# Starting three tiles of a projection block by block instead of two

## The chip, the cores and the metric

The kernel runs on one core of one Trainium2 chip. The metric is device time in microseconds (us) of one execution; lower is better. The core's engines run side by side and meet only through semaphores: TensorE (PE, matrix products; PEld is its loading of the stationary operand), VectorE (DVE), ScalarE (ACT), GpSimd (POOL), and SyncE (SP), whose queue issues most DMAs.

## What is computed

A decoder trunk of two layers over 512 positions of width 1024. Each layer is a mixer (layer 0: a convolution and a gated block side by side; layer 1: a short gated convolution) and a channel mixer that retrieves 16 of 16384 experts in each of 8 heads:

```python
def reference(x, c, ...):
    for l in range(DEPTH):
        sh1, sc1, g1, sh2, sc2, g2 = split(silu(c) @ mod_w[l] + mod_b[l])
        h = modulate(rms_norm(x, norm1_g[l]), sh1, sc1)
        y = conv_gmlp_mixer(h, ...) if l % 2 == 0 else short_conv_mixer(h, ...)
        x = x + g1 * y
        h = modulate(rms_norm(x, norm2_g[l]), sh2, sc2)
        x = x + g2 * peer(h, pk_wq[l], pk_subkeys[l], pk_u[l], pk_v[l])
    return rms_norm(x, final_g)

# conv_gmlp_mixer: z = h @ w_in (16 tiles); ...; cat(a, bout) @ w_out (8 tiles)
# short_conv_mixer: z = h @ w_in (24 tiles); y = gb * conv3(gc * xin); y @ w_out (8 tiles)
# peer: q = h @ wq (16 tiles); scores, top-k; expert products with u_tab and v_tab
```

## The kernel before

**Phases.** The order of the whole is written out by hand, one program for each engine. Six projections are matrix products of an operand `h` (1024 channels in 8 blocks of 128, by 512 positions) with a weight matrix: ev_in (16 tiles), ev_out (8) and q0 (16) in layer 0, od_in (24), od_out (8) and q1 (16) in layer 1. A tile is 128 output channels, its weights are 128x1024. After q0 and q1 come the scores, then 128 expert tiles (`experts`) and 128 value tiles (`accumulate`).

**Two parts of each number.** Every operand of PE is held as a high part and a low part, the rest that the high part leaves. For each block of a tile PE makes three products of 128x128 by 128x512: high weights with high operand, low weights with high operand, high weights with low operand. A tile has 24 products.

**Weights.** SP loads a tile into one of four slots of `w_raw` (L382). ACT makes the high part (`make_hi`, L639), POOL the low part (`make_lo`, L491). The two parts have two buffers each, `w_hi` and `w_lo`, used in turn, and one extra buffer, `w_hi_first` and `w_lo_first`, for tile 0 of a phase. So tile 2's parts can be made while tiles 0 and 1 are still to come, while tile 3's high part goes where tile 1's was: `make_hi` waits until tile 1 is done (`tile_done`). A slot of `w_raw` is loaded anew when both parts have been made.

**Banks.** Tiles 0 and 1 accumulate in banks 0 and 1 of PSUM, tile 2 in bank 3 (`THIRD_BANK`), all later tiles in banks 0 and 1 in turn. ACT empties a bank (`evacuate`, L647), and `step` follows this with the high part of the tile two ahead; for tile 0 nothing follows, as tile 2's high part is made by `make_third_hi` (in od_in the same is written out in a loop):

```python
def step(g, dst, func, **kw):
    evacuate(g // RING, g % RING, dst, func, bank_of(g), **kw)
    if g not in PAIRS:
        make_hi(g // RING, g % RING + 2)
```

**The operand.** At the start of a phase ACT writes the high part of the operand block by block (`hh_ready`; L669 behind a normalisation) and DVE the low part (`hl_ready`; L962, in ev_out L1396, in od_out L1455). `first_projections` takes tiles 0 and 1 together: for each block four products when the high part is there (L1526, L1527) and two when the low part is (L1530). Tile 2 and all after it are done whole by `project` (L1510 to L1512), which waits for both parts of its weights and for its bank.

**Where tile 2's parts are made.** `make_third_hi` stands on ACT ahead of the operand's blocks, except in od_out, where it stands ahead of the last block only:

```python
for c in range(1, KC):
    if c == KC - 1:
        make_third_hi("od_out")
    act.wait_ge(S["z_free"], c + 1)
    nc.scalar.activation(h_hi[:, c, :], y_c[:, c, :], ACT.Copy).then_inc(S["hh_ready"], 1)
```

On POOL the low parts of tiles 2 and 3 stand in `lo_behind_residual` (q0, q1) behind the operand's last block, and `lo_pair` holds tile 2's back in the same way in od_out.

**After tiles 0 and 1.** In ev_in DVE's gated product and convolution (`conv_taps`, L1357 to L1374) start when ACT has emptied both banks. In q0 and q1 the scores follow the last tile, in ev_out and od_out the residual and the next norm.

Of the kernel before, what the change touches and what calls it, by code (L numbers as in the profile page):

```python
# [31 lines left out]
P = 128  # L32
D = 1024
KC = D // P
T = 512
EPS = 1e-6
AC = 512 // P
# [34 lines left out]
RING = 4  # L72
# [71 lines left out]
def build(nc, stream, u_rows, mod_rows, x_in, c_in, cols_in, sk_in, ws_in, bs_in, out, act_dram, gate_dram, x_dram):  # L144
    with ExitStack() as ctx:
        def sb(name, shape, dt=F32):
            return ctx.enter_context(nc.sbuf_tensor(name, shape, dt))

        def sem(name):
            return ctx.enter_context(nc.semaphore(name))  # L150

        ps = [ctx.enter_context(nc.psum_tensor(f"bank{i}", [P, 512], F32)) for i in range(6)]
# [4 lines left out]
        h_hi = sb("h_hi", [P, KC, T], F32R)  # L157
        h_lo = sb("h_lo", [P, KC, T], F32R)
# [150 lines left out]
        S = {n: sem(n) for n in names}  # L309
# [21 lines left out]
        def first_of_phase(grp, s):  # L331

            return isinstance(grp, int) and grp * RING + s in PAIRS
# [5 lines left out]
        def place_of(grp, s):  # L339

            if isinstance(grp, int) and BASE["od_out"] < grp * RING + s < BASE["q1"]:
                return (s + 1) % 2
            return s % 2

        def hi_of(grp, s):
            return w_hi_first[:] if first_of_phase(grp, s) else w_hi[:, place_of(grp, s), :]

        def lo_of(grp, s):
            return w_lo_first[:] if first_of_phase(grp, s) else w_lo[:, place_of(grp, s), :]
# [1143 lines left out]
        def _(pe):  # L1493
            MM = nc.tensor.matmul

            def operands_ready(grp, s):
                pe.wait_ge(S["hi_ready"], grp * RING + s + 1)
                pe.wait_ge(S["lo_ready"], grp * RING + s + 1)

            def project(grp, s, banked=None):  # L1500

                operands_ready(grp, s)
                third = first_of_phase(grp, s - 2)
                if not third:
                    pe.wait_ge(S["evac"], banked - 1)
                o = ps[THIRD_BANK if third else s % 2][:]
                for k in range(KC):
                    hi = hi_of(grp, s)[:, k * P:(k + 1) * P]
                    lo = lo_of(grp, s)[:, k * P:(k + 1) * P]
                    MM(o, hi, h_hi[:, k, :], start=(k == 0), stop=False)  # L1510
                    MM(o, lo, h_hi[:, k, :], start=False, stop=False)  # L1511
                    ins = MM(o, hi, h_lo[:, k, :], start=False, stop=(k == KC - 1))  # L1512
                ins.then_inc(S["tile_done"], 1)

            def first_projections(grp, banked, operand, order=range(KC)):

                for s in range(2):
                    operands_ready(grp, s)
                if banked:
                    pe.wait_ge(S["evac"], banked)  # L1520
                for n, k in enumerate(order):
                    hi = [hi_of(grp, s)[:, k * P:(k + 1) * P] for s in range(2)]
                    lo = [lo_of(grp, s)[:, k * P:(k + 1) * P] for s in range(2)]
                    pe.wait_ge(S["hh_ready"], operand * KC + n + 1)
                    for s in range(2):
                        MM(ps[s][:], hi[s], h_hi[:, k, :], start=(n == 0), stop=False)  # L1526
                        MM(ps[s][:], lo[s], h_hi[:, k, :], start=False, stop=False)  # L1527
                    pe.wait_ge(S["hl_ready"], operand * KC + n + 1)
                    for s in range(2):
                        ins = MM(ps[s][:], hi[s], h_lo[:, k, :], start=False, stop=(n == KC - 1))  # L1530
                        if n == KC - 1:
                            ins.then_inc(S["tile_done"], 1)

            def projections(name, n, operand):
                g, b = BASE[name] // RING, EVAC[name]
                first_projections(g, b, operand)
                for s in range(2, RING):
                    project(g, s, b + s)
                with pe.Fori(1, n // RING) as i:
                    for s in range(RING):  # L1540
                        project(i + g, s, i * RING + (b + s))

            def projections_and_squares(name, operand, n, order=range(KC)):

                g, b = BASE[name] // RING, EVAC[name]
                first_projections(g, b, operand, order)
                for k in range(2, KC):
                    project(g + k // RING, k % RING, b + k)

                pe.wait_ge(S["sq_sum"], (RESIDUAL.index(n) + 1) * (KC - 3))  # L1550
                MM(ps[5][:], ones[:], sq[:, 0, :], start=True, stop=False)
                pe.wait_ge(S["sq_ready"], n * KC + KC - 1)
                MM(ps[5][:], ones[:], sq[:, KC - 2, :], start=False, stop=False)
                pe.wait_ge(S["sq_ready"], (n + 1) * KC)
                MM(ps[5][:], ones[:], sq[:, KC - 1, :], start=False, stop=True).then_inc(S["ssum"], 1)
                spread_busily(n)
# [21 lines left out]
            def spread_busily(n):  # L1578

                keep_busy(3)  # L1580
                spread_roots(ROOTS_BEFORE[n], 5)
                if n < 4:
                    keep_busy(1)
# [21 lines left out]

            def peer_pe(l):
                projections(f"q{l}", Q_TILES, 2 + 3 * l)

                for grp in range(TB * 4):
# [113 lines left out]
            for n in range(N_PE_MODS):  # L1723
                i = KC + PE_MODS.start + n
                pe.wait_ge(mod_a_ld[i % MOD_A_RING], 16 * (i // MOD_A_RING + 1))
                for k in range(KC):
                    ins = MM(ps[4][:, n:n + 1], mod_a_ring[:, i % MOD_A_RING, k * P:(k + 1) * P], c_col[:, k:k + 1],
                             start=(k == 0), stop=(k == KC - 1))
                ins.then_inc(S["shift_mm"], 1)
            first_projections(0, 0, 0)  # L1730
            for g in range(2, 3 * AC + 1):
                project(g // RING, g % RING, g)
            ln_sum(0, ln_bank[0], v_c, S["evac"], 2 * AC)
            project((3 * AC + 1) // RING, (3 * AC + 1) % RING, 3 * AC + 1)
# [6 lines left out]
            for n, tap in enumerate(PE_TAPS):  # L1741
                ins = MM(ps[3][:], tap_diag[:, n, :], a_pad[:, AC - 1, tap:tap + T],
                         start=(n == 0), stop=(n == len(PE_TAPS) - 1))
# [31 lines left out]
            for c in range(1, AC):  # L1775
                mix(c)
            spread_roots(ROOTS_BEFORE[1] - 1, ln_bank[1], 1)
            projections_and_squares("ev_out", 1, 1, OUT_ORDER)
            peer_pe(0)
            sum_shared_squares(2, 0)  # L1780
            projections("od_in", OD_IN, 3)
            projections_and_squares("od_out", 4, 3)
            peer_pe(1)
            sum_shared_squares(4, 1)
# [7 lines left out]
THIRD_BANK = 3  # L1792
# [75 lines left out]
```

## Time and profile before

| | |
|---|---|
| median of 3 runs | 2853.55 us (2852.95 to 2853.76) |
| profiled execution, its own time | 2853.39 us |
| its span, first to last instruction | 2851.7 us |
| PE, PEld busy | 2813.0 us (99%), 2500.7 us (88%) |
| DVE busy | 2307.6 us (81%) |
| ACT, POOL busy | 1200.5 us (42%), 1206.3 us (42%) |
| DMA | 291 GB/s over the span |
| mean granted clock of TensorE | 0.995 of full |

How to read it: PE's products are pipelined and their ends are modelled, so its busy time is not time at its peak; what counts is from one product's start to the next one's. The chain of waits follows the work that ended last back from the last instruction. The timeline gives each instruction's start, its duration and, in brackets, how long its engine had been idle and what ended that. Parts of a phase's name as q0 are those of the code.

### The profile page before, as it was taken

How to read it: one execution, taken by the hardware profiler on the slowest of the kernel's cores; microseconds unless marked ns; L12 is line 12 of the kernel's file. 1: busy time of each engine (PE TensorE's matmuls, PEld its weight loads, DVE VectorE, ACT ScalarE, POOL GpSimd, SP SyncE). 2: the span in 40 equal slices, each digit the busy share in tenths (PEclk: the TensorE clock that was granted, in tenths of full speed). 3: DMA queues.
4: the chain of work that ended last, by engine and by line, in shares of the span. 5: the costliest groups of instructions: out<-in, count | busy, mean ns of one | idle time of the engine just before them, and what ended most of it. 6: DMA issues, size and time to landing. Idle time of an engine off the chain costs nothing.

```text
span 2851.7 us, 46645 instructions
## 1 busy us (share of the span) xinstructions
PE 2813.0 (99%) x15048; PEld 2500.7 (88%) x15048; DVE 2307.6 (81%) x4465; ACT 1200.5 (42%) x1602; POOL 1206.3 (42%) x801
## 2 busy tenths in 40 slices
PE   7999999999999999999999999999999999999998
PEld 5767999999999888888878789999999988888886
DVE  6995799979994888888864508999899858888887
ACT  3443433346663333333332424333566533333333
POOL 2624488873335222222144345888533532222221
PEclk8999999999999999999999999999999999999999
DMA  6347588899999999999844234988999989999995
GB/s 271 141 157 256 197 283 284 292 324 352 369 383 329 344 347 347 341 348 344 319 177 168 77 113 152 315 287 292 313 380 375 369 325 341 349 345 344 350 342 212
DMA packets 301610, 830.71 MB, mean 291 GB/s; under 512 B 29856, under 2 KB 134432, under 8 KB 300832
## 3 DMA queue, kind: packets, MB, share of 16 engines
q1 hardware_dynamic: 180368, 469.57, 46.8%
q0 software_dynamic: 73728, 268.47, 26.3%
q10 hardware_dynamic: 47376, 90.88, 8.3%
q8 instruction: 81, 1.33, 0.2%
q14 instruction: 57, 0.47, 0.0%
HBM read 731.80 MB, written 96.99 MB: 291 GB/s over the span
## 4 chain that ended last, share of the span: by engine, by line
PE 93%; DVE 6%; DMA 1%; ACT 0%; SPq 0%; issue 0%; POOL 0%; DVEq 0%; ACTq 0%; POOLq 0%
PE bank L1640 13%; PE bank L1642 12%; PE bank L1641 12%; PE bank L1694 12%; PE bank L1695 12%; PE bank L1693 12%; PE bank L1510 4%; PE bank L1512 4%; PE bank L1511 4%; PE bank L1662 3%; DVE rows L1368 2%; PE bank L1618 1%; DVE shared L956 1%; DMA shared<-mod_rows 1%; PE bank L1526 0%; PE bank L1530 0%
## 5 line engine op out<-in xcount | busy, mean ns | idle before, releaser
L639 ACT ACTIVATE w_hi<-w_raw 128x1024 fp32r<-128x1024 f32 x342 | 361.8, 1059 | 667.0 <-PE bank L1695 656.3
L1695 PE MATMUL bank<-w_lo,h_hi 128*128 128x512 f32 x1536 | 598.3, 389 | 0.0
L1694 PE MATMUL bank<-w_hi,h_lo 128*128 128x512 f32 x1536 | 598.2, 389 | 0.0
L1693 PE MATMUL bank<-w_hi,h_hi 128*128 128x512 f32 x1536 | 598.1, 389 | 0.0
L1640 PE MATMUL bank<-h_hi,w_hi 128*128 128x384 f32 x1376 | 463.5, 337 | 0.0
L1642 PE MATMUL bank<-h_lo,w_hi 128*128 128x384 f32 x1376 | 460.5, 335 | 0.0
L1641 PE MATMUL bank<-h_hi,w_lo 128*128 128x384 f32 x1376 | 460.3, 334 | 0.0
L1238 DVE TENSOR_TENSOR w_lo<-w_raw,w_hi 128x1024 fp32r<-128x1024 f32 x256 | 314.0, 1227 | 178.4 <-ACT w_hi L639 178.4
L1695 PEld LDWEIGHTS bank<-w_lo,h_hi 128*128 128x128 f32 x1536 | 288.4, 188 | 59.8
L1693 PEld LDWEIGHTS bank<-w_hi,h_hi 128*128 128x128 f32 x1536 | 288.4, 188 | 59.7
L1694 PEld LDWEIGHTS bank<-w_hi,h_lo 128*128 128x128 f32 x1536 | 288.4, 188 | 59.7
L725 ACT ACTIVATE w_hi<-w_raw 128x1024 fp32r<-128x1024 f32 x168 | 179.0, 1065 | 341.1 <-PE bank L1642 341.0
L491 POOL TENSOR_TENSOR w_lo<-w_raw,w_hi 128x1024 fp32r<-128x1024 f32 x82 | 196.6, 2398 | 295.2 <-ACT w_hi L639 267.7
L599 POOL TENSOR_TENSOR w_lo<-w_raw,w_hi 128x1024 fp32r<-128x1024 f32 x112 | 276.1, 2466 | 81.7 <-ACT w_hi L725 65.0
L566 POOL DMA_INDIRECT x<-u_rows,u_idx x172 | 207.6, 1207 | 219.0 <-DVE x L1026 197.1
L579 POOL DMA_INDIRECT shared<-stream,v_idx x128 | 120.4, 941 | 386.6 <-DVE rows L1275 361.5
L1641 PEld LDWEIGHTS bank<-h_hi,w_lo 128*128 128x128 f32 x1376 | 258.5, 188 | 0.0
L1640 PEld LDWEIGHTS bank<-h_hi,w_hi 128*128 128x128 f32 x1376 | 258.4, 188 | 0.0
L1642 PEld LDWEIGHTS bank<-h_lo,w_hi 128*128 128x128 f32 x1376 | 258.3, 188 | 0.0
L1510 PE MATMUL bank<-h_hi,w_hi 128*128 128x512 f32 x608 | 237.9, 391 | 0.8 <-POOL w_lo L491 0.4
L1512 PE MATMUL bank<-h_lo,w_hi 128*128 128x512 f32 x608 | 236.8, 390 | 0.0
L1511 PE MATMUL bank<-h_hi,w_lo 128*128 128x512 f32 x608 | 236.8, 389 | 0.0
(237 smaller groups left out, 5315.8 us busy)
## 6 DMA issues: line engine op xcount, KB each, us to landing
w_raw<-stream SPq DMA_DIRECT2D x600, 512.0 KB, 5.3
act_dram<-act_words ACTq DMA_DIRECT2D x248, 192.0 KB, 5.4
act_words<-act_dram SPq DMA_DIRECT2D x248, 192.0 KB, 5.4
gate_dram<-shared ACTq DMA_DIRECT2D x80, 512.0 KB, 9.0
shared<-gate_dram SPq DMA_DIRECT2D x64, 640.0 KB, 7.2
oh_words<-mod_rows SPq DMA_DIRECT2D x60, 512.0 KB, 4.7
oh_ic<-mod_rows SPq DMA_DIRECT2D x20, 512.0 KB, 5.4
shared<-mod_rows SPq DMA_DIRECT2D x16, 512.0 KB, 14.8
```

The source lines that it names most:

```text
L599: nc.gpsimd.tensor_tensor(u_lo(j), w_raw[:, j % RING, :], u_hi(j).bitcast(F32), ALU.subtract).then_inc(S["lo_ready"], 1)
L639: nc.scalar.activation(hi_of(grp, s), w_raw[:, s, :], ACT.Copy).then_inc(S["hi_ready"], 1)
L1238: V.tensor_tensor(w_lo[:, s % 2, :], w_raw[:, s % RING, :], w_hi[:, s % 2, :].bitcast(F32), ALU.subtract).then_inc(S["lo_ready"], 1)
L1510: MM(o, hi, h_hi[:, k, :], start=(k == 0), stop=False)
L1511: MM(o, lo, h_hi[:, k, :], start=False, stop=False)
L1512: ins = MM(o, hi, h_lo[:, k, :], start=False, stop=(k == KC - 1))
L1640: MM(o, hi, h_hi[:, k, P:T], start=(k == 0), stop=False)
L1641: MM(o, lo, h_hi[:, k, P:T], start=False, stop=False)
L1642: ins = MM(o, hi, h_lo[:, k, P:T], start=False, stop=(k == KC - 1))
L1693: MM(o, p_hi, hi, start=start, stop=False)
L1694: MM(o, p_lo, hi, start=False, stop=False)
L1695: ins = MM(o, p_hi, lo, start=False, stop=stop)
```

## The change

`first_projections` now takes tile 2 along. Behind each block's six products of tiles 0 and 1 it makes two of tile 2, high weights with the high and the low operand, in bank 3; ahead of the first of them it waits for tile 2's high part. After the last block it waits for tile 2's low part and makes the eight products of low weights with the high operand. `project` loses its case for tile 2, and the calls behind `first_projections` begin with tile 3. The instructions of ACT, DVE, POOL and SP are unchanged.

```diff
--- before.py
+++ after.py
@@ -1500,10 +1500,8 @@
             def project(grp, s, banked=None):
 
                 operands_ready(grp, s)
-                third = first_of_phase(grp, s - 2)
-                if not third:
-                    pe.wait_ge(S["evac"], banked - 1)
-                o = ps[THIRD_BANK if third else s % 2][:]
+                pe.wait_ge(S["evac"], banked - 1)
+                o = ps[s % 2][:]
                 for k in range(KC):
                     hi = hi_of(grp, s)[:, k * P:(k + 1) * P]
                     lo = lo_of(grp, s)[:, k * P:(k + 1) * P]
@@ -1530,12 +1528,21 @@
                         ins = MM(ps[s][:], hi[s], h_lo[:, k, :], start=False, stop=(n == KC - 1))
                         if n == KC - 1:
                             ins.then_inc(S["tile_done"], 1)
+                    if n == 0:
+                        pe.wait_ge(S["hi_ready"], grp * RING + 3)
+                    third = hi_of(grp, 2)[:, k * P:(k + 1) * P]
+                    MM(ps[THIRD_BANK][:], third, h_hi[:, k, :], start=(n == 0), stop=False)
+                    MM(ps[THIRD_BANK][:], third, h_lo[:, k, :], start=False, stop=False)
+                pe.wait_ge(S["lo_ready"], grp * RING + 3)
+                for k in range(KC):
+                    ins = MM(ps[THIRD_BANK][:], lo_of(grp, 2)[:, k * P:(k + 1) * P], h_hi[:, k, :], start=False,
+                             stop=(k == KC - 1))
+                ins.then_inc(S["tile_done"], 1)
 
             def projections(name, n, operand):
                 g, b = BASE[name] // RING, EVAC[name]
                 first_projections(g, b, operand)
-                for s in range(2, RING):
-                    project(g, s, b + s)
+                project(g, RING - 1, b + RING - 1)
                 with pe.Fori(1, n // RING) as i:
                     for s in range(RING):
                         project(i + g, s, i * RING + (b + s))
@@ -1544,7 +1551,7 @@
 
                 g, b = BASE[name] // RING, EVAC[name]
                 first_projections(g, b, operand, order)
-                for k in range(2, KC):
+                for k in range(RING - 1, KC):
                     project(g + k // RING, k % RING, b + k)
 
                 pe.wait_ge(S["sq_sum"], (RESIDUAL.index(n) + 1) * (KC - 3))
@@ -1728,7 +1735,7 @@
                              start=(k == 0), stop=(k == KC - 1))
                 ins.then_inc(S["shift_mm"], 1)
             first_projections(0, 0, 0)
-            for g in range(2, 3 * AC + 1):
+            for g in range(RING - 1, 3 * AC + 1):
                 project(g // RING, g % RING, g)
             ln_sum(0, ln_bank[0], v_c, S["evac"], 2 * AC)
             project((3 * AC + 1) // RING, (3 * AC + 1) % RING, 3 * AC + 1)
```

## Rows read from the trace of the kernel before

**Rows 1.** The page: its span, and the chain that ended last by engine.

```profile
span 2851.7 us, 46645 instructions
...
PE 93%; DVE 6%; DMA 1%; ACT 0%; SPq 0%; issue 0%; POOL 0%; DVEq 0%; ACTq 0%; POOLq 0%
```

**Rows 2.** PE's waits: waiting line <- releaser: us in total, times, longest us.

```profile
PE bank L1526 <- ACT h_hi L669: 4.3, 4, 1.8
...
PE bank L1510 <- POOL w_lo L491: 0.4, 2, 0.2
...
PE bank L1510 <- issue: 0.4, 1, 0.4
```

**Rows 3.** Timeline, q0: start, duration, engine, line, operation, out<-in, [idle before <- releaser].

```profile
219.14 0.39 PE L1530 MATMUL bank<-h_lo,w_hi 128*128 128x512 f32 x1
...
226.75 2.40 POOL L491 TENSOR_TENSOR w_lo<-w_raw,w_hi 128x1024 fp32r<-128x1024 f32 x1 [9.66 <-DVE h_lo L962]
...
228.72 0.39 PE L1530 MATMUL bank<-h_lo,w_hi 128*128 128x512 f32 x1
...
229.30 0.47 PE L1510 MATMUL bank<-h_hi,w_hi 128*128 128x512 f32 x1 [0.20 <-POOL w_lo L491]
...
229.88 1.06 ACT L639 ACTIVATE w_hi<-w_raw 128x1024 fp32r<-128x1024 f32 x1
...
231.02 2.39 POOL L491 TENSOR_TENSOR w_lo<-w_raw,w_hi 128x1024 fp32r<-128x1024 f32 x1 [1.87 <-ACT w_hi L639]
...
234.86 0.39 PE L1510 MATMUL bank<-h_hi,w_hi 128*128 128x512 f32 x1
```

**Rows 4.** Timeline, od_in: products of PE and a low part on POOL.

```profile
1440.73 0.40 PE L1530 MATMUL bank<-h_lo,w_hi 128*128 128x512 f32 x1
...
1450.30 0.39 PE L1530 MATMUL bank<-h_lo,w_hi 128*128 128x512 f32 x1
...
1452.61 2.40 POOL L491 TENSOR_TENSOR w_lo<-w_raw,w_hi 128x1024 fp32r<-128x1024 f32 x1 [13.92 <-ACT w_hi L639]
...
1455.97 0.39 PE L1510 MATMUL bank<-h_hi,w_hi 128*128 128x512 f32 x1
```

**Rows 5.** Timeline, ev_out: products of PE and a low part on POOL.

```profile
168.81 0.40 PE L1530 MATMUL bank<-h_lo,w_hi 128*128 128x512 f32 x1
...
173.24 0.50 PE L1530 MATMUL bank<-h_lo,w_hi_first 128*128 128x512 f32 x1 [0.37 <-DVE h_lo L1396]
...
176.32 0.39 PE L1530 MATMUL bank<-h_lo,w_hi 128*128 128x512 f32 x1
...
178.88 2.41 POOL L491 TENSOR_TENSOR w_lo<-w_raw,w_hi 128x1024 fp32r<-128x1024 f32 x1 [34.61 <-ACT w_hi L639]
...
181.99 0.39 PE L1510 MATMUL bank<-h_hi,w_hi 128*128 128x512 f32 x1
```

**Rows 6.** Timeline, od_out: a high part on ACT, products, a low part.

```profile
1574.55 1.04 ACT L639 ACTIVATE w_hi<-w_raw 128x1024 fp32r<-128x1024 f32 x1
...
1582.51 0.39 PE L1530 MATMUL bank<-h_lo,w_hi 128*128 128x512 f32 x1
...
1585.00 2.40 POOL L491 TENSOR_TENSOR w_lo<-w_raw,w_hi 128x1024 fp32r<-128x1024 f32 x1 [5.41 <-ACT w_hi L639]
...
1588.17 0.39 PE L1510 MATMUL bank<-h_hi,w_hi 128*128 128x512 f32 x1
```

**Rows 7.** ev_in: timeline; length, busy us (x count) of PE, PEld, DVE, ACT, POOL, PEclk.

```profile
54.62 0.69 DVE L1357 TENSOR_TENSOR shared<-shared 128x512 f32<-128x512 f32 x1 [10.33 <-ACT shared L647]
...
58.00:100.00 42.00, 41.97 (x185) 34.80 (x186) 41.86 (x62) 20.84 (x35) 34.14 (x16) 1.00 0.43 150
```

**Rows 8.** Ahead of ev_in: timeline of PE; stretches with PEclk, the granted clock.

```profile
23.62 0.80 PE L1569 MATMUL bank<-ident,root_c 128*128 128x128 f32 x2 [3.03 <-POOL root_c L501]
...
23.20:38.70 15.50, 12.45 (x56) 12.10 (x56) 13.80 (x22) 2.31 (x4) 7.36 (x4) 0.50 1.03 407
...
38.70:43.60 4.90, 4.83 (x12) 3.80 (x12) 4.90 (x8) 4.21 (x7) 0.00 (x0) 0.50 1.03 408
```

## The prediction

> **What bounds the kernel now.** I read the page's span and chain first. TensorE (PE) holds 93% of the chain that ended last, VectorE (DVE) 6% [rows 1]. So a microsecond put on or taken off PE at the start of a phase should reach the end, unless DVE sets the pace there. Then I listed PE's waits: between projection tiles PE stands still almost nowhere, and the one wait of this kind on the third tile's low part is 0.2 us, in two phases [rows 2]. That leaves little to win, so the question is what else hangs on the moment at which tiles 0 and 1 are done. For that I read the six phase starts (ev_in, ev_out, q0, od_in, od_out, q1) in the timeline [rows 3 to 7].
>
> What to see there, taking q0 [rows 3]: the last product of tile 1 starts at 228.72. Only then can ACT empty both banks and make the high part of tile 3 in the buffer that tile 1 has left (229.88, 1.06 us), and POOL its low part (231.02, 2.39 us, to 233.41). From the end of a low part to the first product that needs it passes 0.15 us (226.75 + 2.40 = 229.15, product at 229.30). So tile 3 could start at 233.56, which is 4.84 us behind tile 1's last product. I call this distance the chain. Tile 3 starts at 234.86 because tile 2, 24 products long, is in front of it: tile 2 covers the chain.
>
> **What the change does to that.** The number of products stays. Of tile 2's 24, 16 are moved ahead, two behind each block; 14 of them come before tile 1's last product (block 7's two come after), and after it stand only 1 + 2 + 8 = 11 steps before tile 3. A step is (1455.97 - 1450.30) / 25 = 0.227 us [rows 4]. So two things happen: the chain starts later by what the 14 add, up to 14 x 0.227 = 3.17 us, less the waits that they fill; and its cover falls from 24 products and a wait to 11 x 0.227 = 2.49 us. A chain of 4.84 us then leaves PE idle for some 2.35 us, a wait that is not in the trace now. Tile 3 starts at (new last product of tile 1) + chain. I work this out phase by phase.
>
> q0: behind block 0 (tile 1's last product there at 219.14) PE ran the 42 products of blocks 1 to 7 in 9.58 us, 0.228 each: operands came as fast as six products a block use them, so eight will not wait. Tile 1's last product is then 2 + 6 x 8 + 6 = 56 steps on: 219.14 + 12.70 = 231.84. Plus 4.84 is 236.68, against 234.86: **+1.82 us** [rows 3]. q1 shows the same rows and the same wait [rows 2]: **+1.82**.
>
> od_in: 1440.73 + 56 x 0.227 = 1453.43; the chain is 1452.61 + 2.40 + 0.15 - 1450.30 = 4.86; tile 3 at 1458.29 against 1455.97: **+2.32** [rows 4]. Here the blocks held no wait worth filling, so the loss is larger.
>
> ev_out: blocks come slowly, and the third tile does fill waits. The last wait that stays is in block 2; its second product with the low operand starts at 168.81. From there 2 + 4 x 8 + 6 = 40 steps: 177.89 (so 1.57 later than 176.32); the wait for block 5's low part, which ended at 173.24, is filled, as PE now comes there 23 steps behind 168.81, at 174.0. The chain is 178.88 + 2.41 + 0.15 - 176.32 = 5.12; 183.01 against 181.99: **+1.02** [rows 5].
>
> od_out: here the added wait for the third high part bites. It is made behind six blocks of the operand on ACT, 1574.55 + 1.04 = 1575.59, while the new wait stands behind block 0. What is queued behind it on PE are blocks 1 to 7, ready or soon ready; before, they ran in that time. From some 1575.7 (a tenth for the semaphore) 55 steps and 0.08 for the first after a wait give 1588.27; the chain is 1585.00 + 2.40 + 0.15 - 1582.51 = 5.04; 1593.31 against 1588.17: **+5.14**, of which some 2.6 is the wait for the high part [rows 6].
>
> ev_in: what sets the end is DVE. It stands still for 10.33 us until ACT has emptied tile 1's bank, starts its convolution at 54.62 and is then busy for 41.86 of the next 42 us [rows 7]. Eight blocks are ready ahead of PE, so tile 1's last product moves by the full 14 steps, and DVE with it: **+3.17**. PE's own gap there lies beside DVE's work.
>
> Sum: 3.17 + 1.02 + 1.82 + 2.32 + 5.14 + 1.82 = **15.3 us**. Nothing takes it back: the rest of each phase is PE back to back, and the scores, expert and value stages that follow wait for PE.
>
> **Edits that cost nothing.** Bank 3 is now written from block 0 on instead of after block 7; its earlier readers are DVE's diagonal and mixer reads, which the normalisation ahead of each phase already waits for. The wait on the emptied banks for tile 3 was there before. The third's low part (229.15 in q0) is ready before PE comes to it (three steps behind 231.84), so that wait, 0.2 us now, vanishes; it is in the sum. Tile 4 stays covered: its high part follows tile 2's emptying, its low part POOL's low part of tile 3, some 2.3 us into tile 3, which lasts 24 x 0.227 = 5.44. POOL, ACT and SP issue the same work in the same order; SP's weight loads wait for low parts and move with them, four tiles ahead. If the cover of tile 4 were gone, it would start late by up to one low part, 2.39 us, in a phase.
>
> Bounds of the sum: on the high side, a low part on POOL took 2.40 in all these rows; half a microsecond more in five phases is +2.5. On the low side, ev_in's 3.17 is nothing if DVE wins it back in its idle time before ev_out, and od_out's 2.6 is nothing if the high part is there in time: 15.3 - 3.2 - 2.6 = 9.5. I take 15.3, as each term is read in its own phase.
>
> **The clock.** The new gaps have a second price. PE went idle at 20.59, 3.03 us before the products at 23.62, and from 23.2 on the granted clock was 0.50, that is 1.2 instead of 2.4 GHz, still so in 4.9 us of dense products from 38.7 on [rows 8]. In these 4.9 us 12 products ran: 4.9 - 12 x 0.227 = 2.2 us lost. After that PE's longest wait for operands is 1.8 us [rows 2], shorter than the new gaps (2.35 to 2.6 us), so no row shows that the clock stays up over those; against a fall speaks that each of the new ones stands between dense products. [...]
>
> **The rivals.**
> 1. *The wait does not appear, and the filled idle time stays won* (not slower). Place: the start of tile 3. If its operands were there whenever tile 2 ends, tile 3 would follow 2.49 us behind tile 1's last product: ev_out 180.38 (-1.61), q0 and q1 234.33 (-0.53 each), od_in 1455.92 (-0.05), od_out 1590.76 (+2.59), ev_in +3.17 on DVE: +3.0, so 2856.4; with ev_in and od_out at nothing as well, -2.7, so 2850.7. It decides at a chain of 2.49 us. Against it: the chain is 4.84 to 5.12 in four phases, one POOL operation of it alone 2.40. Chance 0.06. It also shows the ceiling: PE's idle time in the blocks that could be filled is worth 2.7 us, under 0.1% of the time.
> 2. *The clock falls in the gaps as well.* One fall adds 2.2 us (2870.9), two 2873.1, one in each of five phases 11 us (2879.7). For: the row at 23.62. Against: dense products on both sides. Chance 0.14, most of it for one or two.
> 3. *PE loses, but ev_in does not* (DVE wins the 3.17 back): 2865.5. Against it: DVE's 41.86 of 42 us. Chance 0.08.
> The forecast without any of these: 0.70. The last 0.02 are for a gain that no row shows.
>
> **How the numbers follow.** The profiled execution took 2853.39, 1.7 us more than its span of 2851.7 [rows 1], and lies 0.16 under the median of the three runs (2853.55). 2853.39 + 15.3 = **2868.7**. Range: down to 2863 (the lower bound of the sum, which takes in rival 3), up to 2876 (one to three falls, or slow low parts); outside are rival 1 and a fall in nearly every gap, about 0.1. A change of 0.2%, 5.7 us, is about what a measurement of this kernel can tell from none. Rival 1 lies within it: same 0.06. Faster by more than that is beyond all the idle time that could be filled: the 0.02. Slower: 0.92.
>
> **What would show it.** In the changed trace: tile 1's last product 3.1 us later against block 0 in q0, q1 and od_in; a wait of PE for POOL's low part in front of tile 3 of some 2.3 us in q0, q1, od_in and od_out and 2.6 in ev_out; in od_out a wait of some 2.4 us behind block 0, released by ACT; in ev_in DVE's first multiplication at 57.8 instead of 54.6; the granted clock at full from ev_in's blocks to the end. Wrong would be: tile 3 following tile 2 without a gap (rival 1), a granted clock under 1 behind the gaps (rival 2), or ev_out's blocks starting less than 3 us later than now (rival 3).

## The result, and the profile after

The changed kernel took 2868.41 us (median of 6 runs, 2867.54 to 2869.17) against 2853.3 for the kernel before: a ratio of 1.0053, with an interval of 1.004 to 1.0066. That is slower by more than the 0.2% that can be told from no change. The forecast was 2868.7. The profiled execution took 2868.01 us, with a span of 2866.2. One execution of `before_psum` below, 3508.09 us at a mean granted clock of 0.752, is left out of the numbers given for it.

The page of the changed kernel: span, and the chain that ended last by engine (answers [rows 1]).

```profile
span 2866.2 us, 46639 instructions
...
PE 96%; DVE 1%; ACT 1%; DMA 1%; issue 0%; SPq 0%; POOL 0%; DVEq 0%; ACTq 0%; POOLq 0%
```

DVE's share of the chain fell from 6% to 1%: a stretch that DVE held before is PE's now. It will turn out to be ev_in.

PE's waits in the changed kernel (waiting line <- releaser: us in total, times, longest; answers [rows 2]). L1508 is the first product of a tile, L1534 the third tile's first product of a block.

```profile
PE bank L1508 <- ACT w_hi L639: 11.0, 5, 2.4
...
PE bank L1508 <- POOL w_lo L491: 3.5, 1, 3.5
...
PE bank L1534 <- ACT w_hi L639: 2.2, 1, 2.2
```

These seven waits are new. Six stand ahead of tile 3, one in each phase; the seventh is od_out's wait for the third high part. The two short waits for POOL's low part ([rows 2], 0.4 us) are gone.

The timeline of q0 in the changed kernel (answers [rows 3]): first product of the phase, the third tile's low products, what the chain consists of, first product of tile 3.

```profile
219.30 0.47 PE L1524 MATMUL bank<-h_hi,w_hi_first 128*128 128x512 f32 x1 [0.82 <-ACT h_hi L669]
...
233.51 0.39 PE L1528 MATMUL bank<-h_lo,w_hi 128*128 128x512 f32 x1
...
234.19 1.98 PE L1538 MATMUL bank<-h_hi,w_lo 128*128 128x512 f32 x8
234.68 1.06 ACT L639 ACTIVATE w_hi<-w_raw 128x1024 fp32r<-128x1024 f32 x1
235.82 4.72 POOL L491 TENSOR_TENSOR w_lo<-w_raw,w_hi 128x1024 fp32r<-128x1024 f32 x2 [5.03 <-ACT w_hi L639]
...
238.28 0.47 PE L1508 MATMUL bank<-h_hi,w_hi 128*128 128x512 f32 x1 [2.12 <-ACT w_hi L639]
```

Tile 1's last product starts at 233.51, tile 3 at 238.28: 4.77 us, the chain. The eight low products end inside it, and PE stands still for 2.12 us. The profile puts the wait down to ACT's high part, but that was done at 235.74; what ends at 238.2 is the first of POOL's two low parts (half of 4.72 behind 235.82). The same rows, from ev_out, od_in and od_out of the changed kernel (answers [rows 4 to 6]):

```profile
178.53 0.39 PE L1528 MATMUL bank<-h_lo,w_hi 128*128 128x512 f32 x1
...
183.54 0.47 PE L1508 MATMUL bank<-h_hi,w_hi 128*128 128x512 f32 x1 [2.36 <-ACT w_hi L639]
...
1457.01 0.39 PE L1528 MATMUL bank<-h_lo,w_hi 128*128 128x512 f32 x1
...
1461.85 0.47 PE L1508 MATMUL bank<-h_hi,w_hi 128*128 128x512 f32 x1 [2.18 <-ACT w_hi L639]
...
1582.14 1.04 ACT L639 ACTIVATE w_hi<-w_raw 128x1024 fp32r<-128x1024 f32 x1
...
1583.23 0.50 PE L1534 MATMUL bank<-h_hi,w_hi 128*128 128x512 f32 x1 [2.24 <-ACT w_hi L639]
...
1600.78 0.47 PE L1508 MATMUL bank<-h_hi,w_hi 128*128 128x512 f32 x1 [2.29 <-ACT w_hi L639]
```

To see where the time went I take, in either profile, the distance from the first product of one phase to that of the next (for q1, to the end of the span). All times in us.

| phase | before | after | difference | forecast |
|---|---|---|---|---|
| ev_in | 124.11 | 124.76 | +0.65 | +3.17 |
| ev_out | 54.79 | 55.78 | +0.99 | +1.02 |
| q0 and what follows | 1221.59 | 1223.53 | +1.94 | +1.82 |
| od_in | 132.51 | 136.54 | +4.03 | +2.32 |
| od_out | 52.08 | 57.16 | +5.08 | +5.14 |
| q1 and what follows | 1227.85 | 1229.67 | +1.82 | +1.82 |
| sum | | | +14.5 | +15.3 |

Four terms are right within 0.12 us. Two are not, with opposite signs: ev_in lost 2.5 less than forecast, od_in 1.7 more.

od_in first. The stretches of the changed kernel behind the gaps of ev_in (60.90) and od_in (1461.85): length, busy us (x count) of PE, PEld, DVE, ACT, POOL, then PEclk, DMA share, GB/s (answers [rows 7, 8]).

```profile
61.00:66.00 5.00, 5.00 (x12) 3.94 (x13) 5.00 (x9) 0.00 (x0) 2.99 (x3) 0.50 0.51 161
...
1463.00:1466.00 3.00, 3.00 (x9) 2.32 (x8) 2.97 (x3) 0.00 (x0) 1.55 (x1) 0.50 0.47 171
...
200.00:1460.00 1260.00, 1254.16 (x6882) 1129.59 (x6880) 1055.59 (x2094) 541.94 (x715) 536.36 (x367) 1.00 0.88 315
```

Behind these two gaps the granted clock was 0.50 (1.2 GHz), and PE ran dense products at half rate; elsewhere between 44 us and the last stage it was 1.00 (2.4 GHz), behind the gaps of ev_out, q0, od_out and q1 too, where tile 3 took 5.52 to 5.57 us. In od_in tile 3's 24 products took 7.16 us (1461.85 to 1469.01) instead of 5.57 as in q0: +1.6, nearly the whole of the miss there. In ev_in they took 8.39, +2.8. And yet ev_in is the phase that lost least. The rows on that stand with the experiments.

### The profile page after: what moved, and what is told of

The parts are those of the page before. It is cut to its first block, busy times and chain, and to the rows that moved or that the text cites. A ratio compares the mean times of both kernels' runs of the same rounds, so it can differ in the third digit from the quotient of the medians.

```text
span 2866.2 us, 46639 instructions
## 1 busy us (share of the span) xinstructions
PE 2816.4 (98%) x15048; PEld 2502.9 (87%) x15048; DVE 2303.1 (80%) x4465; ACT 1200.7 (42%) x1602; POOL 1208.0 (42%) x801
## 4 chain that ended last, share of the span: by engine, by line
PE 96%; DVE 1%; ACT 1%; DMA 1%; issue 0%; SPq 0%; POOL 0%; DVEq 0%; ACTq 0%; POOLq 0%
PE bank L1647 12%; PE bank L1649 12%; PE bank L1648 12%; PE bank L1701 12%; PE bank L1700 12%; PE bank L1702 12%; PE bank L1508 5%; PE bank L1510 4%; PE bank L1509 4%; PE bank L1669 3%; PE bank L1625 1%; PE bank L1524 1%; PE bank L1528 1%; PE bank L1525 1%; DMA shared<-mod_rows 1%; PE bank L1609 0%
## 5 line engine op out<-in xcount | busy, mean ns | idle before, releaser
L1508 PE MATMUL bank<-h_hi,w_hi 128*128 128x512 f32 x560 | 221.0, 395 | 14.6 <-ACT w_hi L639 11.0
L1026 DVE SCALAR_TENSOR_TENSOR x<-x,rows 128x1024 f32<-128x1024 f32 x172 | 205.2, 1216 | 27.1 <-DMA x<-u_rows,u_idx 25.8
L1647 PE MATMUL bank<-h_hi,w_hi_first 128*128 128x384 f32 x672 | 226.0, 336 | 0.0
```

The source lines that it names most:

```text
L1026: V.scalar_tensor_tensor(out=u_row(n), in0=u_row(n), scalar=1.0, in1=rows[:], op0=ALU.mult, op1=ALU.mult, accum_out=dots[:, n:n + 1]).then ...
L1647: MM(o, hi, h_hi[:, k, P:T], start=(k == 0), stop=False)
```

## The experiments

The theory to be tested: (a) the loss is the chain from tile 1's last product to tile 3, uncovered in each phase, plus od_out's wait for the high part; (b) the clock's falls come from the new gaps; (c) ev_in was spared because DVE won its late start back. The rivals stand in each expectation.

### The chain: one ACT step taken out of it, and one put in

`hi_first` makes tile 3's high part ahead of the emptying of banks 0 and 1, in `step` and likewise in od_in's loop:

```diff
 def step(g, dst, func, **kw):
+    if g in PAIRS:
+        make_hi(g // RING, g % RING + 3)
     evacuate(g // RING, g % RING, dst, func, bank_of(g), **kw)
-    if g not in PAIRS:
+    if g not in PAIRS and g - 1 not in PAIRS:
         make_hi(g // RING, g % RING + 2)
```

> The changed kernel, but in every phase ACT makes the high part of tile 3 ahead of emptying the banks of tiles 0 and 1, not behind it. Theory (the chain from tile 1's last product to tile 3 sets the loss): the chain is shorter by the two emptyings, 1.09 to 1.27 us, so PE's wait in front of tile 3 falls from 2.1 to 2.4 us to 0.9 to 1.2 in ev_out, q0, od_in, od_out and q1, together 5.7 us; the fall of the clock in od_in, 1.7 us, may go with it; in ev_in DVE starts 1.06 later and PE's gap is 2.4 shorter, between -0.7 and +1. Time 2861 to 2863.5. Rival (the gaps cost by the clock that falls in them, the waits themselves are hidden further on): only the falls in ev_in and od_in go, 2865 to 2867.

`hi_late` does the reverse: it adds a copy that the kernel doesn't need, 128x768 on ACT, between the emptying and that high part (here in `step`; od_in's loop gets the same).

```diff
     evacuate(g // RING, g % RING, dst, func, bank_of(g), **kw)
+    if g - 1 in PAIRS:
+        nc.scalar.activation(spare[:], c_row[:, 0:768], ACT.Copy)
     if g not in PAIRS:
```

> The changed kernel with one needless copy of 128x768 on ACT, some 0.8 us, ahead of the high part of tile 3 in every phase. Theory (the chain from tile 1's last product to tile 3 sets tile 3's start): PE's wait in front of tile 3 grows by 0.8 us in ev_out, q0, od_in, od_out and q1, together 4.0 us; the longer gaps can bring one more fall of the clock, 1.6 us; time 2871.5 to 2874.5. Rival (something else than ACT's high part holds tile 3, or the wait is hidden further on): 2868.4 to 2869.5.

Measured: `hi_first` 2864.52 us (2862.42 to 2865.57), ratio 1.0039 [1.0025, 1.0053]; `hi_late` 2875.29 us (2874.38 to 2876.01), ratio 1.0077 [1.0062, 1.0091]. PE's waits of `hi_first`, then the first products of tile 3 in ev_out, q0 and od_out of `hi_late`:

```profile
PE bank L1512 <- POOL w_lo L491: 8.6, 6, 1.5
```

```profile
184.36 0.47 PE L1513 MATMUL bank<-h_hi,w_hi 128*128 128x512 f32 x1 [3.08 <-ACT w_hi L640]
...
239.80 0.47 PE L1513 MATMUL bank<-h_hi,w_hi 128*128 128x512 f32 x1 [2.84 <-issue]
...
1605.39 0.47 PE L1513 MATMUL bank<-h_hi,w_hi 128*128 128x512 f32 x1 [3.02 <-ACT w_hi L640]
```

The six gaps follow the chain in both directions: 1.43 to 1.45 us with the step out of it, 2.1 to 2.4 in the changed kernel (3.53 in ev_in), 2.83 to 3.08 with 0.75 us more in it (4.26 in ev_in). So (a) holds as to the gaps. Neither time fell into the theory's range, though.

`hi_first` came out above 2861 to 2863.5, for two reasons. Its gaps were not 0.9 to 1.2: emptying bank 0 had run beside tile 1's last product (in q0 of the changed kernel from 233.71 on, 0.20 us behind that product's start) and was no part of the chain, so taking it out gave nothing. And ev_in took 1.5 us longer than in the changed kernel (126.25 against 124.76). With the shorter gap and no fall behind it PE was ready earlier, and DVE set the end of the phase, later than in the changed kernel: its first multiplication waits for both banks to be emptied, now behind the high part, and came 20.21 us behind the phase's first product instead of 18.76, and DVE was also held up beside POOL, as is shown below under `filler`. The other five phases won 5.4 together, 1.6 of that from the fall that is gone in od_in. The clock fell behind none of the six shorter gaps; it fell once, later in ev_in (from 126 us on), behind a wait of 1.97.

`hi_late` came out above its range, 2871.5 to 2874.5, by the clock: the expectation had allowed for one more fall, and there were two. The falls lay behind the gaps of ev_in, q0, od_in and od_out, so in q0 and od_out as well, where the changed kernel had none. Tile 3 took 7.15 us in q0 there and 7.18 in od_out. Two stretches of `hi_late`, same columns as above:

```profile
241.00:244.00 3.00, 3.00 (x9) 2.35 (x8) 0.00 (x0) 0.00 (x0) 1.04 (x1) 0.50 0.94 324
...
1606.50:1609.00 2.50, 2.50 (x8) 1.91 (x7) 2.12 (x1) 0.00 (x0) 1.57 (x1) 0.50 0.60 210
```

The longest gap but ev_in's, 3.08 in ev_out, was not followed by a fall.

### od_out's high part made earlier

```diff
 for c in range(1, KC):
-    if c == KC - 1:
+    if c == 1:
         make_third_hi("od_out")
```

> The changed kernel, but in od_out ACT makes the high part of tile 2 ahead of the operand's second block instead of its eighth. Theory: PE's wait behind block 0 (2.24 us) goes, tile 1's last product and tile 3 come 2.3 to 2.6 earlier against the phase's start, the wait in front of tile 3 stays at some 2.3. Time 2865.8 to 2866.2. Rival: blocks 1 to 7 of the operand are 1.04 us later on ACT, PE waits for them instead, and the time stays at 2868.4.

Measured: 2867.67 us (2867.03 to 2868.39), ratio 1.005 [1.0034, 1.0067]. The timeline of od_out in this run, ACT's high part, the first products of the third tile's first block, and of tile 3:

```profile
1579.64 1.05 ACT L639 ACTIVATE w_hi<-w_raw 128x1024 fp32r<-128x1024 f32 x1
...
1581.45 0.39 PE L1534 MATMUL bank<-h_hi,w_hi 128*128 128x512 f32 x1
...
1598.86 0.47 PE L1508 MATMUL bank<-h_hi,w_hi 128*128 128x512 f32 x1 [2.29 <-ACT w_hi L639]
...
1600.89 0.63 PE L1509 MATMUL bank<-h_hi,w_lo 128*128 128x512 f32 x1
1601.31 0.63 PE L1510 MATMUL bank<-h_lo,w_hi 128*128 128x512 f32 x1
```

The wait behind block 0 is gone, and tile 3 comes 18.87 us behind the phase's first product instead of 21.41: 2.54 won, as the theory had it. The gap of 2.29 stays; so od_out's two losses, the high part and the chain, are separate and add up. The time fell by only 0.7, to above the theory's 2865.8 to 2866.2: the clock fell behind this gap (products 0.43 apart), where the changed kernel had kept it, and tile 3 took 7.16 us. That gave 1.6 back.

### The gaps filled with products

`filler` puts eight products that nobody reads behind the third tile, into bank 5.

```diff
     ins.then_inc(S["tile_done"], 1)
+    for _ in range(8):
+        MM(ps[5][:], hi_of(grp, 0)[:, 0:P], h_hi[:, 0, :], start=True, stop=True)
```

> The changed kernel with eight products more behind tile 2 in every phase, into bank 5, whose result nobody reads: 1.8 us of work in the gap in front of tile 3, which delays nothing as long as the gap is longer. Theory (two falls of the clock, behind the gaps of ev_in and od_in, are part of the loss): the granted clock stays at 1.00 from ev_in's blocks to the end, od_in takes 1.7 us less, ev_in up to 2 less, time 2864.7 to 2866.7. Rival (the falls are hidden, or come from something else than the gap): 2868.4, or the clock falls as before.

Measured: 2869.64 us (2868.86 to 2870.3), ratio 1.0058 [1.0041, 1.0075]: above the theory's range. One stretch of this run, from ev_in's blocks to the last stage, same columns:

```profile
44.00:2840.00 2796.00, 2778.61 (x14929) 2476.38 (x14928) 2260.61 (x4379) 1176.16 (x1565) 1195.40 (x782) 1.00 0.81 290
```

With the gaps filled the clock stays full throughout, and tile 3 takes 5.54 to 5.57 us in every phase: (b) holds. od_in lasts 134.99 us instead of 136.54, the 1.6 of its fall; against before that is +2.48, close to the forecast 2.32. But ev_in now lasts 126.84, +2.73 against before. So in ev_in the full clock made the phase longer. The rows of DVE's gated product L1357 (two operands in SBUF; there are four, one for each block of channels) and of POOL's work next to it show why. L969 is where DVE waits for PE near the end of the phase. First before (its first product took 0.69 and stands in [rows 7]), then the changed kernel, then `filler`:

```profile
76.30 2.40 POOL L491 TENSOR_TENSOR w_lo<-w_raw,w_hi 128x1024 fp32r<-128x1024 f32 x1 [0.68 <-ACT w_hi L639]
...
76.67 2.59 DVE L1357 TENSOR_TENSOR shared<-shared 128x512 f32<-128x512 f32 x1
...
100.42 2.40 POOL L520 TENSOR_TENSOR oh_words<-oh_words,c_row 128x1024 f32<-128x1024 f32 x1
...
100.60 2.77 DVE L1357 TENSOR_TENSOR shared<-shared 128x512 f32<-128x512 f32 x1
...
126.54 2.39 POOL L491 TENSOR_TENSOR w_lo<-w_raw,w_hi 128x1024 fp32r<-128x1024 f32 x1 [9.80 <-ACT w_hi L639]
...
127.10 2.38 DVE L1357 TENSOR_TENSOR shared<-shared 128x512 f32<-128x512 f32 x1
...
154.05 2.48 DVE L969 SCALAR_TENSOR_TENSOR shared<-bank,shared 128x512 f32<-128x512 f32 x4 [1.29 <-PE bank L1602]
```

```profile
57.52 0.69 DVE L1357 TENSOR_TENSOR shared<-shared 128x512 f32<-128x512 f32 x1 [13.24 <-ACT shared L647]
...
78.91 2.40 POOL L520 TENSOR_TENSOR oh_words<-oh_words,c_row 128x1024 f32<-128x1024 f32 x1
...
79.56 2.30 DVE L1357 TENSOR_TENSOR shared<-shared 128x512 f32<-128x512 f32 x1
...
103.20 0.69 DVE L1357 TENSOR_TENSOR shared<-shared 128x512 f32<-128x512 f32 x1
...
127.62 0.69 DVE L1357 TENSOR_TENSOR shared<-shared 128x512 f32<-128x512 f32 x1
...
154.69 2.48 DVE L969 SCALAR_TENSOR_TENSOR shared<-bank,shared 128x512 f32<-128x512 f32 x4 [4.02 <-PE bank L1609]
```

```profile
79.53 2.58 DVE L1357 TENSOR_TENSOR shared<-shared 128x512 f32<-128x512 f32 x1
...
103.46 2.77 DVE L1357 TENSOR_TENSOR shared<-shared 128x512 f32<-128x512 f32 x1
...
129.95 2.38 DVE L1357 TENSOR_TENSOR shared<-shared 128x512 f32<-128x512 f32 x1
```

Where a POOL operation is already under way, the product ends 0.55 us behind it (78.70 and 79.26, 102.82 and 103.37, 128.93 and 129.48), however long that takes; where none is, it takes 0.69. Before, three of four were held up; in the changed kernel one. POOL's work hangs on PE's pace. In the changed kernel tile 3 of ev_in came 2.9 us late and lost another 2.8 to the clock, while DVE started 2.9 late: POOL's work moved past DVE's products, and 4.1 us of waiting went out of DVE's row. Another 1.25 went out at a small instruction behind the fourth product (L933, 128x4): before it took 1.42 us, to 0.03 behind the end of a POOL operation, and in the changed kernel 0.17. DVE then waited 4.02 us for PE at L969 instead of 1.29, so PE set the end. In `filler` PE and DVE are late alike, three of the four products meet POOL as before, and ev_in pays DVE's late start in full. The other runs agree: `hi_late` and `od_out_early`, with a fall behind ev_in's gap, had one product held up there and 124.76 and 124.78 us; `hi_first`, without that fall, had three (1.09, 1.20 and 2.34 us), a small instruction of 2.32 us instead of 0.16, and 126.25. In `filler` and `hi_first` DVE's wait for PE is back at 1.29 us.

The Trainium skill (SBUF — State Buffer, "Who interferes with whom") says that a VectorE instruction with two SBUF inputs contends with a GpSimd instruction that reads SBUF, that what they contend for is an exclusive lock, and that issue order decides who blocks. The rows above agree, to the ends 0.55 us apart. So the engines do not meet only through semaphores, as the opening of this document has it: here two of them met inside an instruction.

### The gated product by itself

If that is the cause, it should show in the kernel before too. `before_stt` writes the same product as another instruction, with both operands left in SBUF. `before_psum` has ACT empty the gate of three of the four blocks into free banks of PSUM (2, 4 and 5), so that one operand is not in SBUF, and PE wait for the third gated product ahead of the sums that use bank 4. `after_psum` is the same edit on the changed kernel.

```diff
-V.tensor_tensor(a_pad[:, c, PAD:PAD + T], glu_in(c, 0), glu_in(c, 1), ALU.mult
+V.scalar_tensor_tensor(out=a_pad[:, c, PAD:PAD + T], in0=glu_in(c, 0), scalar=1.0,
+                       in1=glu_in(c, 1), op0=ALU.mult, op1=ALU.mult
```

```diff
+GATE_BANK = {1: 2, 2: 4, 3: 5}
 def glu_in(c, which):
+    if which and c in GATE_BANK:
+        return ps[GATE_BANK[c]][:]
...
+pe.wait_ge(S["glu_done"], 3)
 ln_sum(0, ln_bank[0], v_c, S["evac"], 2 * AC)
```

> The kernel before with one edit in ev_in: DVE's gated product (two operands from SBUF) is a scalar_tensor_tensor with scalar 1.0 instead of a tensor_tensor. In the kernel before three of its four took 2.4 to 2.8 us instead of 0.69, each beside an operation of POOL; in the changed kernel only one did, which gave DVE 4 us back. Theory (it is the form of the instruction): all four take 0.7, DVE is 5.7 us ahead, PE's own work takes over as the bound of ev_in some 2 to 4 us earlier than now, time 2849 to 2851.5. Rival (any DVE instruction with two operands from SBUF waits for a POOL operation that has begun): the three stay at 2.4 to 2.8, time 2853.3.

> The kernel before with one edit in ev_in: for three of the four channel blocks ACT empties the gate's tile into a free bank of PSUM (2, 4, 5) instead of SBUF, so that DVE's gated product reads one operand from SBUF and one from PSUM; PE waits for the third gated product ahead of using bank 4. Theory (a DVE instruction with two operands from SBUF waits for a POOL operation under way, one with one does not): all four gated products take 0.7 us, DVE is 5.7 us ahead, PE has its operands early and ev_out starts 4 to 5.5 us earlier; time 2847.5 to 2849.5. Rival (PE was as near to being the bound of ev_in as DVE): 1.5 us or less, 2851.5 to 2853.

> The changed kernel with the same edit as before_psum. Theory (in the changed kernel PE sets the end of ev_in, as its tiles start 2.9 us later and run 6 us at the lower clock): DVE's gain is hidden, ev_out starts at most 0.5 us earlier than in the changed kernel; time 2867.5 to 2868.6, 19 to 20.5 above before_psum, so ev_in's own share of the change is 5 to 6 us there. Rival (DVE still sets ev_in's end in the changed kernel): 2863 to 2866.

Measured: `before_stt` 2853.75 us (2852.86 to 2855.04), ratio 1.0001 [0.9992, 1.0011]; `before_psum` 2848.75 us (2847.91 to 2849.13), ratio 0.9983 [0.9974, 0.9992]; `after_psum` 2869.08 us (2867.88 to 2869.57), ratio 1.0053 [1.0038, 1.0068]. The products in `before_stt`, then in `before_psum`, with a POOL operation beside one of them and DVE's wait for PE (here L973):

```profile
78.21 2.58 DVE L1357 SCALAR_TENSOR_TENSOR shared<-shared 128x512 f32<-128x512 f32 x1
...
102.13 2.78 DVE L1357 SCALAR_TENSOR_TENSOR shared<-shared 128x512 f32<-128x512 f32 x1
```

```profile
77.09 0.69 DVE L1361 TENSOR_TENSOR shared<-shared,bank 128x512 f32<-128x512 f32 x1
...
98.48 2.41 POOL L495 TENSOR_TENSOR w_lo<-w_raw,w_hi 128x1024 fp32r<-128x1024 f32 x1 [0.66 <-ACT w_hi L643]
...
99.12 0.69 DVE L1361 TENSOR_TENSOR shared<-shared,bank 128x512 f32<-128x512 f32 x1
...
123.54 0.69 DVE L1361 TENSOR_TENSOR shared<-shared,bank 128x512 f32<-128x512 f32 x1
...
149.42 2.48 DVE L973 SCALAR_TENSOR_TENSOR shared<-bank,shared 128x512 f32<-128x512 f32 x4 [3.18 <-PE bank L1606]
```

The form of the instruction doesn't matter (the rival's result); where the operand lies does. Of the three products of `before_psum` two began beside a POOL operation under way (76.72 to 79.13 and 98.48 to 100.89) and were not held up; the third began 0.15 ahead of one. With the hold-ups gone, ev_in of the kernel before lasts 119.32 us instead of 124.11 and ends on a longer wait of DVE for PE, 3.18 us instead of 1.29: it has become PE's. This kernel is faster than both, by 0.17% and 0.7%.

On the changed kernel the same edit is worth nothing: 0.7 us more in the median, with intervals that overlap almost wholly, and 0.5 above the theory's 2867.5 to 2868.6. All four products took 0.69 there too, and DVE waited 4.02 us for PE, as in the changed kernel itself:

```profile
154.62 2.48 DVE L973 SCALAR_TENSOR_TENSOR shared<-bank,shared 128x512 f32<-128x512 f32 x4 [4.02 <-PE bank L1613]
```

So the end of ev_in was PE's already. That is the answer on (c): DVE won its late start back, and more, and what remains of ev_in's loss is PE's gap and its clock. Seen from `before_psum`, where PE sets the end, ev_in costs +4.89 in `after_psum` (124.21 against 119.32; the theory had said 5 to 6), and the whole change 20.33 us instead of 15.1; the theory had said 19 to 20.5.

The falls lay in other places again in `after_psum`: ev_in once, ev_out, and inside od_out's blocks behind the wait for the high part, and none in od_in. Its stretches in ev_out and od_out, and the one behind od_in's gap of 2.19 us:

```profile
185.50:188.50 3.00, 3.00 (x9) 2.35 (x8) 3.00 (x6) 0.00 (x0) 0.69 (x1) 0.52 0.94 298
1585.00:1588.00 3.00, 3.00 (x9) 2.32 (x8) 3.00 (x6) 0.00 (x0) 2.08 (x1) 0.53 0.00 0
1463.00:1473.00 10.00, 9.60 (x42) 8.00 (x43) 7.74 (x9) 1.55 (x2) 5.29 (x3) 1.00 0.52 184
```

## Why the prediction was right, and where it was not

**The chain and its cover: right.** Tile 1's last product was forecast 3.1 us later against the phase's start and came 3.16 later in q0 and 3.14 in od_in and q1. The chain was forecast at 4.84 to 5.12 and measured 4.77 (q0), 5.01 (ev_out), 4.84 (od_in), 4.95 (od_out) and 4.76 (q1). The gaps were 2.10 to 2.36 against a forecast of 2.35 to 2.6; what stands ahead of the gap filled 2.65 in q0 (4.77 - 2.12), not 2.49, as the run of the last product comes on top of the steps. Tile 3 came later by 1.79, 0.91, 2.31, 5.01 and 1.78, against 1.82, 1.02, 2.32, 5.14 and 1.82. That the gaps are the chain is shown by `hi_first` and `hi_late`, which moved all six of them.

**od_out: right.** The wait behind block 0 was 2.24 us, forecast 2.4. `od_out_early` shows that it is worth 2.54 by itself, forecast 2.6.

**Edits that cost nothing: right.** The third low part was there in time, tile 4 followed tile 3 without a wait in every phase, and no phase lost more than 0.15 beyond tile 3's delay, but for the clock.

**ev_in: a term mis-sized, 3.17 forecast and 0.65 measured.** The first half of the step was right: DVE's first multiplication came at 57.52, 2.90 later (forecast 57.8). What failed is "and DVE with it: +3.17" with "PE's own gap lies beside DVE's work". I took DVE's 41.86 busy of 42 us as work that can't shrink. Three of its four gated products were held up by POOL, 2.59, 2.77 and 2.38 us instead of 0.69, the first of them within those 42 us, and a row that groups DVE's work counts the whole of them as busy. When PE moved against DVE, two of the three hold-ups went and the third shrank to 2.30, DVE waited 4.02 us for PE instead of 1.29, and PE set the end of the phase. Rival 3 came true in its result (ev_out's blocks started 0.64 later), not by its mechanism: DVE had no idle time to give, but waits inside its instructions. With PE and DVE shifted alike (`filler`) the term is 2.73, near the forecast.

**The clock: rival 2, at two places.** I had left the clock at full speed behind the gaps. It fell behind ev_in's and od_in's. A fall was priced at 2.2 us and cost 1.6 in od_in. ev_in's longer fall, 2.8 us on tile 3, was on PE's side of a phase that DVE used to end, and it is what moved POOL's work. The Trainium skill (TensorE: Matmul & The Clock Gate, "HAM oscillation — how this bites in real kernels") tells of a kernel whose groups of products each wait some 3 to 5 us for a DMA and each start at half rate. Of the six gaps ahead of tile 3 in the changed kernel two were followed by such a start (3.53 and 2.18 us) and four were not (2.36, 2.12, 2.29 and 2.10), so the length of the gap does not tell them apart here.

**The sum: right, with two misses that nearly cancel.** 2868.7 lies 0.3 us from the median, yet -2.5 in ev_in and +1.7 in od_in are in it. That it came so near is luck: two signs that the prediction had named as wrong, a granted clock under 1 behind the gaps and ev_out's blocks less than 3 us later, both appeared. The four other terms, 9.80 forecast, measured 9.83. Both misses hang on the clock's falls: in `filler`, where the clock stays up as the forecast assumed, the six phases lose 2.73, 1.08, 1.95, 2.48, 5.17 and 1.89, together 15.3, which is the forecast's sum.

**What stays open.** Which gaps bring the clock down. A gap of 2.18 us in od_in did in the changed kernel, one of 2.19 at the same place in `after_psum` didn't, and 3.08 in ev_out of `hi_late` didn't either, while 2.36 there in `after_psum` did. The runs show the price and that filling the gap prevents it, not the rule. Each profile is one execution, and executions of one kernel differ too: of the five of `hi_first` one took 2862.42 us at a mean granted clock of 0.997, the others 2864.32 to 2865.57 at 0.995. A buffer of its own for tile 3's high part, which would take tile 1 out of the chain, was not tried.

## What to carry to other kernels

When work is moved forward behind a producer, look at what it used to stand in front of: here 24 products hid a chain of 5 us (empty a bank, split the next weights), and the idle time that the move could fill was 2.7 us in all. Before taking an engine's busy time as a floor, list one operation's durations one by one: an instruction that takes 0.69 us in one place and 2.77 in another is waiting, and moving its neighbours changes it. Compare a restructured kernel phase by phase, since a sum can be right with terms that are wrong.

## What the hardware showed that was not expected

- A DVE product of 128x512 with both operands in SBUF took 0.69 us alone and up to 2.78 when a POOL operation had begun before it, in two forms of instruction; with one operand in PSUM it took 0.69 beside a POOL operation under way, twice in `before_psum` and twice in `after_psum`. That edit took ev_in from 124.11 to 119.32 us in the kernel before.
- The granted clock fell to 0.50 behind some waits of PE of 1.97 to 4.26 us and not behind others of up to 3.08. A fall cost 1.6 us on a tile of 24 products in most places (7.14 to 7.18 us) and up to 2.8 in ev_in; eight unneeded products in the gap kept the clock at 1.00.
- A lower clock on PE can leave a phase shorter than a full one: ev_in lasted 124.76 us with the fall and 126.84 without, as PE's delay took POOL's work out of DVE's way.
